# Rows of a token group built ahead in PSUM and copied to SBUF before the expert dots

### What is the reference?

```python
best_s, best_pos = lax.top_k(cand_s, PEER_TOPK)
expert = jnp.take_along_axis(cand_i, best_pos, axis=-1)
gate = jax.nn.softmax(best_s, axis=-1)
u_sel = jnp.take(u, expert, axis=0)
v_sel = jnp.take(v, expert, axis=0)
act = jax.nn.gelu(jnp.einsum('btd,bthkd->bthk', hx, u_sel), approximate=False)
return jnp.einsum('bthk,bthkd->btd', (gate * act).astype(h.dtype), v_sel)
```

### What does the change do?

`unit_rows` of the next group is now issued in the middle of the last unit of the group before it, at `j == 2`, and waits only until the rows that stand in PSUM have been copied away. VectorE copies the rows to an SBUF tile `rows_s` when a group opens, with a drain on each side, and the dots read that tile in place of PSUM.

```diff
+        rows_s = sb("rows_of_group", [P, D])
...
             if u:
-                slots_done(pe, "dots_done", TOPK * u)
+                pe.wait_ge(S("rows_taken"), group_of(u))
...
             if ks[0] == 0 and opens_group(u):
                 dve.wait_ge(S("rows_ready"), group_of(u) + 1)
+                dve.drain()
+                nc.vector.tensor_copy(rows_s[:], rows_x).then_inc(S("rows_taken"), 1)
+                dve.drain()
...
-                nc.vector.tensor_tensor_reduce(out=slot, in0=slot, in1=rows_x, scale=1.0, scalar=0.0,
+                nc.vector.tensor_tensor_reduce(out=slot, in0=slot, in1=rows_s[:], scale=1.0, scalar=0.0,
                                                op0=ALU.mult, op1=ALU.add, accum_out=dots[:, u % 2, k:k + 1])\
...
             for s in range(1, units + 2):
-                if s < units and opens_group(s):
-                    unit_rows(pe, s)
                 for j in range(4):
+                    if j == 2 and s < units and closes_group(s) and s + 1 < units:
+                        unit_rows(pe, s + 1)
                     late_queries_pe(pe, 4 * s + j)
```

### What does the profiler show before the change?

One profiled execution on the slowest core, in us unless ns is written; L12 is line 12 of the kernel. 1 busy time (PEld: TensorE's weight loads), 2 busy tenths in 40 slices (PEclk: granted clock), 3 DMA queues, 4 the chain that ended last, 5 costly groups with the idle time before them and its releaser, 6 DMA issues.

```text
span 2125.0 us, 19164 instructions
## 1 busy us (share of the span) xinstructions
PE 1515.7 (71%) x6422; PEld 610.0 (29%) x6422; DVE 1184.8 (56%) x2799; ACT 278.4 (13%) x539; POOL 1025.4 (48%) x1099
## 2 busy tenths in 40 slices
PE   7879999573666566567878776677687756666566
PEld 6736666372323111102223222022232210111100
DVE  3640000548675666585668545856756666666552
ACT  2231111111000010010222111011311110000000
POOL 2000000014666666675556655655456566666665
PEclk9979999785788767657997987589789866566557
DMA  8203445127999999999999999999989999999998
GB/s 311 100 30 130 156 158 237 30 67 254 349 364 358 364 402 409 341 386 347 410 409 344 404 409 349 363 365 409 352 326 409 410 341 383 363 357 356 358 373 328
DMA packets 189387, 669.93 MB, mean 315 GB/s; under 512 B 19806, under 2 KB 20960, under 8 KB 188016
## 3 DMA queue, kind: packets, MB, share of 16 engines
q0 software_dynamic: 152064, 553.72, 68.2%
q1 hardware_dynamic: 37232, 115.09, 14.3%
HBM read 667.68 MB, written 1.05 MB: 315 GB/s over the span
## 4 chain that ended last, share of the span: by engine, by line
PE 21%; DMA 19%; POOL 18%; issue 13%; DVE 7%; another core or an unknown queue 3%; ACT 1%; DVEq 1%; POOLq 0%; ACTq 0%
POOL big L505 18%; DMA big<-in_peer_v,expert 16%; PE ps L551 7%; PE ps L691 4%; DVE big L568 4%; PE ps L534 4%; DMA big<-in_peer_u,expert 3%; PE ps L334 2%; DVEq L446 1%; PE ps L785 1%; PE ps L787 1%; PE ps L834 0%; PE ps L1657 0%; PE ps L760 0%
## 5 line engine op out<-in xcount | busy, mean ns | idle before, releaser
L551 PE MATMUL ps<-big,diag 128*32 128x512 f32 (+1 forms) x2112 | 703.5, 823 | 430.4 <-DMA big<-in_peer_v,expert 288.9
L568 DVE CUSTOM_DVE_ANT_0 big<-big,ps 128x1024 f32<-128x1024 f32 x528 | 622.8, 1218 | 361.1 <-DMA big<-in_peer_u,expert 162.7
L505 POOL DMA_INDIRECT big<-in_peer_u,expert x528 | 503.2, 953 | 349.0 <-issue 145.3
L505 POOL DMA_INDIRECT big<-in_peer_v,expert x528 | 505.6, 958 | 340.5 <-PE ps L551 139.2
L551 PEld LDWEIGHTS ps<-big,diag 128*32 128x32 f32 (+1 forms) x2112 | 89.8, 125 | 955.8 <-DMA big<-in_peer_v,expert 649.6
L691 PE MATMUL ps<-big 128*128 128x512 f32 x384 | 201.4, 648 | 5.8 <-ACT big L939 4.6
L1585 POOL MEMSET big<- 128x128 f32 x3 | 0.5, 202 | 375.1 <-POOLq L1449 375.1
L230 DVE RECIPROCAL stats<-stats 128x1 f32<-128x1 f32 (+1 forms) x17 | 2.7, 161 | 253.1 <-ACT stats L224 250.3
L534 PE MATMUL ps<-ident,big 128*32 128x128 f32 x1024 | 85.8, 360 | 53.2 <-issue 52.3
L1505 PE MATMUL ps<-ua,big 128*128 128x256 f32 x512 | 116.4, 382 | 0.0
L1516 PE MATMUL ps<-big,sc 128*128 128x512 f32 x256 | 114.4, 592 | 0.0
(11 more groups left out here) (293 smaller groups left out, 1211.6 us busy)
## 6 DMA issues: line engine op xcount, KB each, us to landing
big<-in_mlp_w SPq DMA_DIRECT2D x16, 2048.0 KB, 7.9
big<-in_w_kv SPq DMA_DIRECT2D x32, 512.0 KB
big<-in_peer_wq SPq DMA_DIRECT2D x32, 512.0 KB
big<-in_w_in SPq DMA_DIRECT2D x5, 2048.0 KB, 17.8
big<-in_peer_u,expert POOLq DMA_INDIRECT x528
big<-in_peer_v,expert POOLq DMA_INDIRECT x528
big<-in_peer_wq SPq DMA_DIRECT2D x1, 8192.0 KB, 27.2
big<-in_w_q SPq DMA_DIRECT2D x16, 512.0 KB
```

Source lines behind the costliest of these rows:

```text
L505: nc.gpsimd.indirect_dma_start(out=ring[n % len(ring)], out_offset=None, in_=rows[name], in_offset=bass.IndirectOffsetOnAxis(ap=expert[:, ...
L551: last = nc.tensor.matmul(acc[r:r + tokens, :], placed(u, tokens)[:, k, :], ring_v[n % len(ring_v)][:, BANK * half:BANK * (half + 1)], sta ...
L568: nc.vector.tensor_tensor_reduce(out=slot, in0=slot, in1=rows_x, scale=1.0, scalar=0.0, op0=ALU.mult, op1=ALU.add, accum_out=dots[:, u % 2 ...
```

### What were the times without the change?

| what | before |
|---|---|
| median of 3 runs | 2125.94 us |
| profiled execution, its own time / its span | 2126.74 us / 2125.0 us |
| busy PE / DVE / ACT / POOL | 1515.7 / 1184.8 / 278.4 / 1025.4 us |
| dots, DVE L568: count, busy, mean | 528, 622.8 us, 1218 ns |
| gathers of `u`, POOL L505: count, busy, mean | 528, 503.2 us, 953 ns |
| gathers of `v`, POOL L505: count, busy, mean | 528, 505.6 us, 958 ns |
| rows, PE L534: matmuls, busy | 1024, 85.8 us |
| granted TensorE clock, mean | 0.786 |

### Faster or slower?

New time over old: 1.0050, so close to no change.

The changed kernel takes 2137.45 us (median of 22 runs) against 2126.26 us of the kernel before in the same rounds: ratio 1.0050, 95% interval 1.0036 to 1.0064, so 11 us slower. One run of each kernel was far slower (2527 and 3947 us) and is left out of the ratio. The forecast was 60 us slower.

The account below looks back on a forecast made before the run. It took gather issue on GpSimd and transfer to bound the kernel together, with some 13% of GpSimd spare. Held gathers' 100 us less a 40 us net gain at the openings gave 60 us slower: 2,185 us, range 2,125 to 2,240.

Parts of the forecast that it names:

- the term that the forecast put at 100 us: Gathers on GpSimd held up by dots with two SBUF operands: 210 us more there, about half hidden, 100 us reaching the end.
- VectorE waits 130 us for the rows at the openings, and the change removes it: Where a new group's first dots begin: VectorE's 130 us of waits for rows over 14 openings go away.
- That is worth 3 to 4 us of the end per opening, 55 us: At 17 openings, ending the wait for rows gains 3 to 4 us of the end each, about 55 us.
- The copies give back 1.3 us each, 22 us, partly hidden: On VectorE, copies and drains cost some 1.3 us each, 22 us, partly hidden, leaving a net gain of about 40 us.
- A dot with two SBUF operands holds up a gather that begins in it; a custom dot does so as a plain product does: GpSimd's gather waits for its SBUF read until the VectorE operation ends: 1.40 us against 0.94 us, read from a product.
- Four gathers in ten fall into a dot and wait 0.5 us each, 210 us more on GpSimd: Dots fill 600 of 1,500 us, so 0.4 of 1,056 gathers wait about 0.5 us: 210 us more on GpSimd.
- Half of it, 100 us, reaches the end: GpSimd's spare time and the saturated attention stretches hide about half of the 210 us; 100 us reach the end.
- The strongest other side: the custom dot holds nothing up, and 2,085 us remain: Custom dots don't hold up GpSimd's gathers, so the openings' gain is left, about 2,085 us; chance of faster 0.2.
- two terms that aren't independent: The net gain at the openings, about 40 us, and the held gathers' cost, 100 us, combined to 60 us slower.

### Why was the prediction right on the direction and wrong on the size?

The forecast said slower by 60 us; it was 11 us. The main cause of the small number is that the delay of the gathers hardly reaches the end: the dots from SBUF made the gathers 198 us longer in total, and GpSimd's waits in front of them became 191 us shorter. With the new order, the copies and the dots still from PSUM (a test kernel, all of whose dots read half of the first group's rows) the time was already 1.0044 of the kernel before, and with the same dots from SBUF 1.0053. So in the new order the SBUF operand costs 2 us, within the noise, and the 11 us are what is left of the copies, which cost 22.6 us when added alone, after the new order took back only 13 us. It took back so little because the build of the rows, taken off VectorE's path, lies between TensorE's value products and takes up to 16 us; with the builds left out that kernel fell from 1.0044 to 0.9862, 39 us.

The same 11 us can be added up in another order, and that sum is measured too: copies 22.6 us, then SBUF dots with the rows still built at the opening 40 us, then the new order, which takes back 52 us. The terms depend on each other, so no one of them owns the 11 us. In both sums the term that the forecast put at 100 us is the one furthest off. By the first sum the forecast's direction is partly luck: the kernel is slower there for its copies, and not for the held gathers.

- *VectorE waits 130 us for the rows at the openings, and the change removes it.* Right: no dot waits for the rows in the profile after; the only wait for them is 3.6 us ahead of the first copy.
- *That is worth 3 to 4 us of the end per opening, 55 us.* Near the 52 us that the order is worth with dots from SBUF, but wrong as forecast, from the kernel before: with dots from PSUM it was 13 us. GpSimd's wait for the dots was followed to its release, but not what the moved build would stop next. GpSimd has two rings to wait for: its waits for the dots fell from 141.7 to 45.9 us in the change, and with dots from PSUM its waits for the value products rose from 139.2 to 208.6 us. Without the second stall the move would have been worth about 50 us there too: 13 us, and 36 more with builds of 16 instructions in place of 64.
- *The copies give back 1.3 us each, 22 us, partly hidden.* The size was right, the hiding was not seen: added alone to the kernel before they cost 22.6 us.
- *A dot with two SBUF operands holds up a gather that begins in it; a custom dot does so as a plain product does.* Right. Gathers begun just inside a dot took 1.93 and 1.99 us against 0.94 us, and the mean gather fell back from 1.13 to 0.95 us when the dots read PSUM with everything else kept. This is the rule of the Trainium skill, SBUF — State Buffer, "Who interferes with whom", that an instruction of VectorE with two SBUF inputs contends with a GpSimd instruction that reads SBUF; the trace agrees with it.
- *Four gathers in ten fall into a dot and wait 0.5 us each, 210 us more on GpSimd.* Right: 364 of 1,056 began in a dot, 0.53 us longer in the mean, and in total it was 198 us. (The share 0.4 took the stretch as 1,500 us; the gathers run for some 1,650 us, which gives 0.36.)
- *Half of it, 100 us, reaches the end.* Wrong, and the term that missed by most. It was weighed against GpSimd's 13% of spare time per plain stretch and then halved by feel. Measured, 2 us of it reached the end in the new order, within the noise, about 24 us in the new order with short builds, and 40 us in the old order. With dots from PSUM these kernels had 288 to 332 us of waits of over 1 us in front of gathers, and a longer issue mostly shortens the next wait.
- *The strongest other side: the custom dot holds nothing up, and 2,085 us remain.* It falls on both counts: it does hold the gathers, and without that the time didn't fall either.

The forecast added two terms that aren't independent. With PSUM dots the order is worth 13 us, with SBUF dots 52. I read this as the openings costing more when GpSimd has less slack; that reading was not tested by itself. In the changed kernel GpSimd waits 92.6 us for value products, and 208.6 us in the same order with dots from PSUM: there the longer gathers take the place of the stall that the new order brings.

What stays open is why the builds' instructions come so slowly. The gaps inside a build, 6.7 of the 15.7 us in the longest one, stand as time in which TensorE waited for nothing that the profile shows; that they go with the number of instructions is shown, what supplies them late is not.

### What carries over to other kernels?

When a job is moved off one engine's path, ask what the engine that does it is kept from meanwhile, and which ring or buffer that holds up: an in-order issuer with two rings stops for either. Count instructions as well as columns when a block of small matmuls stands between latency-critical ones; 16 wide instructions in place of 64 small ones kept four fifths of TensorE's busy time and lost the stall (in a test kernel whose wide matmuls don't give the right rows; a build with few instructions that does was not written). And before a cost on a part-idle engine is carried to the end, take the waits it can eat from the profile: here some 200 us of added issue time met about 300 us of waits, and 2 to 40 us of it reached the end.

### What did the runs show of the hardware?

- The dot of 128x1024 took 1218 ns with its second operand in PSUM and 1226 ns in SBUF: the operand's place costs the dot 8 ns, and the gathers 0.19 us each on average over all 1,056.
- A gather that begins 0.05 us into a dot with two SBUF operands takes 1.99 us instead of 0.94, and the later it begins in the dot, the less: 1.68 us in the median 0.3 to 0.4 us into it, 1.09 us at 0.9 to 1.0. The 14 gathers that began during a copy from PSUM to SBUF of the same 128x1024 took 0.94 us.
- 64 matmuls of 128 columns took from 2.7 to 15.7 us from the first to the last in one and the same run. The rate of the gathers alone doesn't tell them apart: 2.7 us at 411 GB/s, 15.2 us at 413. Gaps of 0.3 to 1.1 us made up 6.7 us of the longest; in another run single gaps reached 2.4 us.
